# Hybrid diffusion layer on one core: another order of the instructions in the loop over the recurrent heads

### Which function is being tuned?

```python
# h = modulate(rmsnorm(x)); 7 x 512 columns of w_in: conv a, conv b, q, i (= v), f forward, f backward, g
f = lb + (1 - lb) * sigmoid(f_logits)          # log_f = log(f), k = 1 - f, 4 heads of 128
def step(state, xs):                           # gla_scan: over chunks, forward and reversed
    b = cumsum(gc); b_last = b[-1]
    new_state = exp(b_last) * state + (kc * exp(b_last - b)).T @ vc
    o = (qc * exp(b)) @ state + (scores(qc, kc, decay) causal) @ vc
o = o_forward + o_backward                     # context tokens only set the first state
y = o * rsqrt(mean(o * o) + EPS)
hg = y * norm_g * silu(g)
# concat with the convolution group, output projection, residual, then 16 experts of width 1024
```

### What was edited?

The instructions themselves are the same. ACT, DVE and PE get another order within a step; POOL and SP are as they were.

```diff
@@ ACT
                 turn(0, 0)
-                exps(0, 1)
                 gate(0, 2)
 ...
                         for r, j in due(h, i, 9, prev, cur):
                             squares(r, j)
+                        if there(i + 1, prev, cur, nxt):
+                            exps(h, i + 1)
+                        for r, j in due(h, i, 10, prev, cur):
+                            inverse_root(r, j)
                         if there(i + 2, prev, cur, nxt):
                             logs(h, i + 2)
                         for r, j in due(h, i, 9, prev, cur):
                             mean_log(r, j)
                         if there(i + 1, prev, cur, nxt):
                             turn(h, i + 1)
-                        if there(i + 2, prev, cur, nxt):
-                            exps(h, i + 2)
+                        if there(i + 3, prev, cur, nxt):
+                            gate(h, i + 3)
                         for r, j in due(h, i, 10, prev, cur):
-                            inverse_root(r, j)
+                            half_tanh(r, j)
                         for r, j in due(h, i, 11, prev, cur):
                             cast(r, j)
                         if nxt and i in (6, 7):
                             split(h + 1, i - 6)
-                        for r, j in due(h, i, 10, prev, cur):
-                            half_tanh(r, j)
-                        if there(i + 3, prev, cur, nxt):
-                            gate(h, i + 3)
@@ DVE
                 forget(0, 1)
-                sums(0, 1)
 ...
                     for i in steps(cur):
+                        if there(i + 1, prev, cur, nxt):
+                            sums(h, i + 1)
+                        if there(i + 2, prev, cur, nxt):
+                            forget(h, i + 2)
                         if cur:
                             mask(h, i)
+                            chain(h, i)
                         if there(i + 1, prev, cur, nxt):
                             decay_q(h, i + 1)
-                        if there(i + 2, prev, cur, nxt):
-                            forget(h, i + 2)
+                            decay_q_start(h, i + 1)
                         if i - 2 < (NU if cur else 0) and there(i - 2, prev, cur, nxt):
                             collect(h, i - 2)
-                        if cur:
-                            chain(h, i)
-                        if there(i + 2, prev, cur, nxt):
-                            sums(h, i + 2)
-                        if there(i + 1, prev, cur, nxt):
-                            decay_q_start(h, i + 1)
+                        for r, j in due(h, i, 10, prev, cur):
+                            gated(r, j)
                         for r, j in due(h, i, 11, prev, cur):
                             read(r, j)
-                        for r, j in due(h, i, 10, prev, cur):
-                            gated(r, j)
@@ PE
                         for mm in range(12):
+                            if ahead:
+                                project(h, i + 3, mm)
                             if mm < ST:
                                 if cur:
                                     update(h, i, mm)
                             elif ...:
                                 output(h, i - 1, mm - ST)
-                            if ahead:
-                                project(h, i + 3, mm)
```

### Where does the old version spend its time?

The page is one execution under the profiler, slowest core; times in us unless marked ns, Lnnn a source line. Parts: engine busy times, 40 slices in busy tenths (PEclk is TensorE's granted clock), DMA queues, the critical chain, the costliest instruction groups (busy, mean ns, idle before and its releaser), DMA issues. The chain is left out here.

```text
span 2537.0 us, 38841 instructions
## 1 busy us (share of the span) xinstructions
PE 2269.9 (89%) x14873; PEld 1538.4 (61%) x15020; DVE 1555.3 (61%) x2214; ACT 1038.6 (41%) x1329; POOL 524.8 (21%) x554
## 2 busy tenths in 40 slices
PE   6779999999598899876998289999999999999996
PEld 2334444444397878763554177777777777777773
DVE  1644999743366877853333646666666666666666
ACT  1321101145356565553444134444444444444445
POOL 0010000100354554632333301111111111111111
PEclk9889999999799999978999589999999999999998
DMA  7544101222301111005443366667777666767676
GB/s 257 189 137 95 34 17 30 87 55 75 112 9 47 53 38 52 22 25 197 157 154 117 124 229 225 222 224 229 232 232 232 224 222 223 225 231 231 223 248 250
DMA packets 217155, 379.54 MB, mean 150 GB/s; under 512 B 43469, under 2 KB 72781, under 8 KB 216537
## 3 DMA queue, kind: packets, MB, share of 16 engines
q1 hardware_dynamic: 200168, 320.86, 37.7%
q0 software_dynamic: 16896, 57.52, 8.4%
HBM read 314.62 MB, written 63.72 MB: 149 GB/s over the span
## 5 line engine op out<-in xcount | busy, mean ns | idle before, releaser
L89 PE MATMUL pgu<-xhi,mwhi 128*128 128x256 bf16 x2048 | 559.0, 273 | 0.8 <-DVE xlo L2065 0.8
L90 PE MATMUL pgu<-xlo,mwhi 128*128 128x256 bf16 x2048 | 559.1, 273 | 0.0
L91 PE MATMUL pgu<-xhi,mwlo 128*128 128x256 bf16 x2048 | 559.0, 273 | 0.0
L2070 DVE TENSOR_TENSOR mwlo<-mwst,mwhi 128x2048 bf16<-128x2048 f32 x187 | 426.8, 2283 | 0.0
L1974 ACT ACTIVATE mwhi<-mwst 128x2048 bf16<-128x2048 f32 x186 | 350.8, 1902 | 0.0
L1982 ACT ACTIVATE thb<-pgu 128x256 f32<-128x256 f32 x128 | 49.1, 384 | 549.8 <-PE pgu L91 549.8
L547 DVE SCALAR_TENSOR_TENSOR co<-u,taps,co 128x1984 f32<-128x1984 f32 (+22 forms) x120 | 234.1, 1951 | 3.7
L89 PEld LDWEIGHTS pgu<-xhi,mwhi 128*128 128x128 bf16 x2048 | 200.6, 98 | 25.8 <-DVE xlo L2065 1.1
L90 PEld LDWEIGHTS pgu<-xlo,mwhi 128*128 128x128 bf16 x2048 | 200.6, 98 | 24.6
L91 PEld LDWEIGHTS pgu<-xhi,mwlo 128*128 128x128 bf16 x2048 | 200.7, 98 | 23.6
L1914 POOL TENSOR_TENSOR mpflag<-mpflag 1x1 f32<-1x1 f32 x46 | 37.1, 806 | 854.5 <-DVE ysb L2097 579.1
(11 more groups left out here) (296 smaller groups left out, 4361.8 us busy)
## 6 DMA issues: line engine op xcount, KB each, us to landing
mwst<-in_w_gate SPq DMA_DIRECT2D x32, 2048.0 KB, 9.2
mwst<-in_w_up SPq DMA_DIRECT2D x32, 2048.0 KB, 7.9
mwst<-in_w_down SPq DMA_DIRECT2D x32, 2048.0 KB, 10.8
ada<-in_ada_w SPq DMA_DIRECT2D x12, 2048.0 KB
wst<-in_w_in SPq DMA_DIRECT2D x20, 512.0 KB, 5.0
s_rows<-row SPq DMA_DIRECT2D x16, 520.0 KB, 2.8
xb<-in_x SPq DMA_DIRECT2D x4, 2048.0 KB, 13.1
mx<-s_mixed SPq DMA_DIRECT2D x16, 512.0 KB, 3.9
```

The lines of the kernel that those rows point to most:

```text
L89: nc.tensor.matmul(out, lh, rh, start=(k == 0), stop=False)
L90: nc.tensor.matmul(out, lh, rl, start=False, stop=False)
L91: last = nc.tensor.matmul(out, ll, rh, start=False, stop=(k == n - 1))
L2070: nc.vector.tensor_tensor(wlo[:, b, ks], wst[:, b % NS, ks], whi[:, b, ks], ALU.subtract)\
```

### What were the times without the change?

| what | us |
|---|---|
| median of 3 runs (2537.03 to 2538.86) | 2538.66 |
| the profiled execution | 2538.86 |
| its span, first to last instruction | 2537.0 |
| PE busy, whole span | 2269.9 |
| DVE busy, whole span | 1555.3 |
| ACT busy, whole span | 1038.6 |
| POOL busy, whole span | 524.8 |

### Faster or slower?

New time over old: 1.0366, so slower.

The changed kernel takes 2631.43 us, the median of four runs (2630.52 to 2632.53), against 2538.76 us for the kernel before beside it (2537.03 to 2539.86). The ratio is 1.0366, 95% interval 1.0348 to 1.0384: 3.7% slower, +92.7 us. The forecast was 2620 (+81.8), with a range of 2583 to 2652.

The account below looks back on a forecast made before the run. TensorE, busy 89%, was taken to bound the kernel before, a gate-to-gate chain the long steps after. 2538.9 + 81.8 (readout 32.0, 4 to 5 2.5, split 22.4, 9 to 0 -5.1, clock 30.0) = 2620.7, said 2620; range 2583 to 2652.

Parts of the forecast that it names:

- The mechanism: Heads stage, long steps: sums wait behind gate, half_tanh, gated and read, closing a gate-to-gate chain over four engines; tail 12.46 us.
- The markers: Trace signs for right: windows 14.4, 15.2, 11.0 and 9.2 us; scan right behind read; TensorE waiting 2 us for KK, KX.
- The clock term: Six long intervals, three heads: TensorE's gaps lower its clock, 1.67 us lost in each, +30.0 us (readout 20.0, split 10.0).
- The rival without the clock: Long intervals: TensorE waits in the chain but its clock stays up; 2591 us, chance 0.22.
- the argument from a window that ran at 1.00 with over 1 us of idle: Interval 2 to 3 before ran at clock 1.00 with 1.36 us idle, so the clock loss could be under 30.0 us.
- The readout term: Intervals 0 to 1 through 3 to 4, three heads: 14.44, then 15.18 us each; +32.0, and 20.0 for the clock.
- The rival with a clock that stays low longer: Low clock also covers the first half of the projections in half of the 18 long intervals; 2653 us, chance 0.18.
- The split term: Intervals 6 to 7 and 7 to 8, three heads: weight split and sums queue behind the gate; +22.4, and 10.0 for clock.
- the fill: Start of the heads stage, taken with the drain: smaller lead costs, earlier gate wins; put at 0, about 5 us either way.
- The cover that I named for the plain step: Steps without readout: chain of 10.76 us just fits under TensorE's 10.99, 0.2 us to spare; put at 0.
- this sign: Head 0's steps without readout clearly over 11 us would show the plain step's cover failing, with a time above the sum.
- TensorE's order: A projection one place earlier moves an update by one matmul, about 0.2 us, and waits for nothing late; put at 0.

Follow-up runs that it names:

- both fillers: Changed kernel plus unused matmuls in the long steps, ten ahead of the transposes and eight ahead of the scores: 2610.67 us, ratio 1.0274.
- one line undone: Changed kernel with ScalarE's weight split back ahead of the gate in steps 6 and 7: 2606.22 us, ratio 1.0261.
- The first filler: Changed kernel plus ten unused matmuls ahead of the transposes in each long step: 2619.09 us, ratio 1.0314.
- the second experiment: Changed kernel with VectorE's sums of unit i+2 again at the end of step i, ahead of gated and read: 2605.15 us, ratio 1.0262.

### Why was the prediction right, and where it missed?

**The mechanism held.** The chain from gate to gate closes as described, link by link. In 861.90 to 879.01 the links are 0.50, 0.65, 0.61, 0.66, 2.27, 0.66, 0.79, 1.34, 1.01, 2.73 and 5.89, together 17.11. The forecast 15.18 used the same links with 4.12 for the last and 2.42 for the third product; the two differences, 1.77 and 0.3, are the 1.9 us that the window is longer, with smaller ones between. The markers stood where they were named, or near: the scan behind `read`, TensorE waiting 2.34 us for KK and 1.77 for KX (named: 2 and more), 10.89 in 5 to 6, 9.5 in 9 to 0 against a named 9.2. Moving the lead back brings the four readout intervals to 49.5 us, against 49.3 before: that shows the cause rather than arguing it.

**The clock term was owed with readout, and its size was near there.** By the filler it is at least 24.5 us in the twelve readout windows (208.3 us without, 183.8 with both fillers), against 20.0. After the 1.77 us wait in the window above TensorE's matmul of 512 columns took 0.61 us and the score pairs 0.47, where it takes 0.38 and 0.30 at the end of the same window: that is the lower of its two levels and the return to the higher. The Trainium skill, page "TensorE: Matmul & The Clock Gate", section "HAM oscillation — how this bites in real kernels", says that such rounds pay for the fall anew each time; the trace agrees, since each of the twelve windows has a mean clock of 0.73 to 0.90. The rival without the clock (2591) falls, and with it the argument from a window that ran at 1.00 with over 1 us of idle: its sum of idle time said little on a window with one wait of 1.77.

**The readout term was too small**, 60.3 us against 52.0. The chain without the clock is about 36 (61.3 - 49.3 for three heads) and not 32.0, and the clock took 24.5 and not 20.0. The windows differ, too: 1 to 2 is 17.59 us at 0.81 in head 1, but 19.01 us at 0.73 in head 2, where the same 72 matmuls keep TensorE busy 14.45 us instead of 13.03. The rival with a clock that stays low longer is seen in such windows, not in half of them.

**The split term was too large**, 26.4 against 32.4. The six windows average 15.1, where 16.1 was forecast: the 6 to 7 ones 15.6 and the 7 to 8 ones 14.5. The term that was mis-sized is the clock's, put at 1.67 in each. In 6 to 7 of head 1 (901.22 to 917.03) TensorE waits 1.87 us before the scores, and the last link, first score to gate, takes 4.28 us, 1.2 over my 3.1. In 7 to 8 it waits 1.42, the scores run at the higher level from the first pair on (0.31 us), and the last link takes 3.08. The mean of 0.74 there comes from the first half of the step, which is off the chain: the low level lasts until 924.5, and the transposes start at 926.39, hardly held up. Head 0 agrees: with both fillers, at 1.00, its two split windows are 0.8 us shorter and no shorter. So I estimate the clock at 2 to 4 us in these six windows (three times 0.8 to 1.2) and not 10.0, while the chain without it, 14.5, was near my 14.42. Since one line undone is worth 25 us, the mechanism is shown and only this size was off.

**The step that failed is the fill, put at 0 with about 5 either way.** Head 0's first two intervals grew from 9.51 and 9.16 us to 13.69 and 13.85, +8.9. The cover that I named for the plain step (10.99 us of TensorE's work over a chain of 10.76) is not there: in the fill TensorE has 57 and 70 matmuls to do instead of 86. The rows to see it were at hand, in the windows 0 to 1 and 1 to 2 of head 0 before:

```profile
691.44:700.95 9.51, 7.78 (x54) 5.92 (x55) 6.36 (x14) 5.78 (x10) 8.20 (x9) 1.00 0.05 15
700.95:710.11 9.16, 9.11 (x69) 7.70 (x69) 6.50 (x18) 5.79 (x8) 3.60 (x7) 1.00 0.01 2
```

The chain alone would give 1.3 and 1.6 us more, and two more clock losses and stretched products (3.15 and 3.67 us for the third, in the trace after) make the rest. The first filler, with both windows at a clock of 1.00, brings them to 12.05 and 12.18. The prediction had named this sign (head 0's steps without readout clearly over 11 us, and then a time above the sum), and it came in these two steps; the plain ones of head 0 took 10.85. A cover has to be checked for each kind of step, not for the commonest.

**What came out right for too simple a reason:** the prediction took `half_tanh` for the wait that matters. It was the first of three that the runs show closing the loop, `half_tanh` to `gated`, `read` to `cast` and `inverse_root` to `normed`, with a fourth, `decay_q_start` behind TensorE's outputs, that the traces suggest. Undoing only the one I had named (the second experiment) gave 26 of 93 us back. The two errors of size, 8 too little for the readout and 6 too much for the split, nearly cancelled in the sum, which is luck; the fill's 8.9 is most of the 11 us that the total is off.

**TensorE's order** was put at 0 and measured at 0 in the kernel before.

### What carries over to other kernels?

When engines work through fixed lists, ask for each list what stands behind an instruction that waits, and follow it until you come back to where you started; if it closes within one step, its length is a floor under the step whatever the engines' busy shares are. Slack bought with lead (the sums and exponentials two units ahead) is invisible in busy times and in the waits, since the wait it hides costs nothing until the lead is gone. Put what the most engines wait for first in a list, put the instruction whose result is wanted last (here `cast`, which GpSimd's `low` reads a step later) last, and move the releasing instruction (the gate) up only when nothing needed elsewhere stays behind it.

### What did the runs show of the hardware?

- **Two short waits close together bring TensorE's clock down.** A wait of 2.34 us for KK, then transposes and one projection (870.49 to 871.36), then a wait of 1.77 us before the scores: the clock fell behind the second wait, and the window's mean is 0.90. Filling the earlier wait alone did not hold the clock in 2 to 3 (0.90); filling both did (1.00). In 7 to 8 of head 1, with 1.42 us before the scores and hardly a wait before the transposes, the scores ran at the higher level.
- **VectorE and GpSimd stretch each other.** The third product took 1.79 us where VectorE was idle for the first 0.8 us of it (from 701.25 in the kernel before) and 2.42 in the earlier trace rows; now it took 2.68 beside other VectorE work, 3.15 beside the scan and 3.67 in head 0; a scan of 1.22 us took 2.90 beside GpSimd's `keep` and `low`. The Trainium skill, page "SBUF — State Buffer", section "SBUF: two separate sides", says that a VectorE instruction with two inputs in SBUF and a GpSimd one that reads SBUF hold the ports they share in turn, each for its whole instruction. By that rule the scan, which reads `segm` and E, waits and is not slowed; the trace agrees with its length, but doesn't show which of the two it is. So taking work out of a chain and putting it beside GpSimd's part of the chain need not win its whole duration: in the second experiment the scan moved beside the third product, which grew from 2.68 to 3.15 us.
